# A decoder block on eight cores: the adaLN projection interleaved with the first RMSNorm, and the modulation applied in place afterwards

## What was changed

The allocations of hT and of the norm's buffers move ahead of those of the projection, and the barrier between the two stages is dropped. One loop now does both: for every second tile it adds one projection group after the statistics of the next tile and before the transposes of this one, so the 12 groups lie beside tiles 0 to 22. The evictions of the first norm are plain copies, without scale and shift. After the loop come, as before, the column matmuls, modc and the broadcasts, and then eight operations of 128 x 4096 that apply scale and shift to hT in place, four on ScalarE and four on GpSimd. The projection uses PSUM banks 6 and 7, the transposes 0 and 1. The norm within the MLP keeps scale and shift in its evictions.

```diff
+    def norm_te(xn, xnkey, dst_fn, dstkeys_fn, col0, tpb, plain=False):
...
         for k in range(8):
+            if plain:
+                P.add('act', lambda E, k=k: E.activation(out=dst_fn(k), in_=tpv[:, k, :], func=AF.Copy),
+                      reads=[PS(tpb)], writes=dstkeys_fn(k))
+                continue
...
-    for cg in range(12):
+    def p0_group(cg):
         sl = cg % 2
...
-        b = cg % 2
+        b = 6 + cg % 2
...
+    cgn = 0
+    a_stats(0)
+    for i in range(nta):
+        if i + 1 < nta:
+            a_stats(i + 1)
+        if i % 2 == 0 and cgn < 12:
+            p0_group(cgn)
+            cgn += 1
+        norm_te(xnA[i % 2], ('xn', i % 2), lambda k, i=i: hT[:, k, i * 128:(i + 1) * 128],
+                lambda k, i=i: [('hT', i, k)], 0, i % 2, plain=True)
+    while cgn < 12:
+        p0_group(cgn)
+        cgn += 1
...
-    P.barrier()
-    mem.top = mark_persist
...
+    for k in range(8):
+        hk = [('hT', i, k) for i in range(NT)]
+        gsc = modc[:, k:k + 1]
+        shc = modc[:, 8 + k:9 + k]
+        if k % 2 == 0:
             P.add('act', lambda E, k=k, gsc=gsc, shc=shc: E.activation(
+                out=hT[:, k, :], in_=hT[:, k, :], func=AF.Identity, bias=shc, scale=gsc),
+                reads=hk + ['modc'], writes=hk)
+        else:
+            P.add('pool', lambda E, k=k, gsc=gsc, shc=shc: E.tensor_scalar(
+                out=hT[:, k, :], in0=hT[:, k, :], scalar1=gsc, scalar2=shc, op0=ALU.mult, op1=ALU.add),
+                reads=hk + ['modc'], writes=hk)
```

More of the change, by code:

```diff
@@ L297, in build_program, with norm_stats @@
     mark_persist = mem.top
+    hT = mem.bf16(KC * S).rearrange('p (k t) -> p k t', k=KC)
+    mark_hT = mem.top
+    def norm_stats(src, src_keys, i, xn, xnkey, junk):
+        ssc = stat[:, 0 + (i % 64): 1 + (i % 64)]
+        msc = stat[:, 64 + (i % 64): 65 + (i % 64)]
+        rsc = stat[:, 128 + (i % 64): 129 + (i % 64)]
+        rdc = stat[:, 192 + (i % 64): 193 + (i % 64)]
+        ks = ('st', i % 64)
+        P.add('act', lambda E: E.activation(out=junk, in_=src, func=AF.Square, accum_out=ssc),
+              reads=src_keys, writes=['junk', ks])
+        P.add('dve', lambda E: E.tensor_scalar(out=msc, in0=ssc, scalar1=1.0 / D, scalar2=EPS,
+                                               op0=ALU.mult, op1=ALU.add), reads=[ks], writes=[ks])
+        P.add('act', lambda E: E.activation(out=rsc, in_=msc, func=AF.Sqrt), reads=[ks], writes=[ks])
+        P.add('dve', lambda E: E.reciprocal(out=rdc, in_=rsc), reads=[ks], writes=[ks])
+        P.add('dve', lambda E: E.tensor_scalar(out=xn, in0=src, scalar1=rdc, scalar2=None, op0=ALU.mult),
+              reads=list(src_keys) + [ks], writes=[xnkey])
@@ new lines, in norm_te @@
+    def norm_te(xn, xnkey, dst_fn, dstkeys_fn, col0, tpb, plain=False):
+        tpv = psb(tpb).rearrange('p (k t) -> p k t', k=8)
+        for k in range(8):
+            P.add('pe', lambda E, k=k: E.transpose(out=tpv[:, k, :], in_=xn[:, k * 128:(k + 1) * 128],
+                                                   identity=idb),
+                  reads=[xnkey, 'idb'], writes=[PS(tpb)])
+        for k in range(8):
+            if plain:
+                P.add('act', lambda E, k=k: E.activation(out=dst_fn(k), in_=tpv[:, k, :], func=AF.Copy),
+                      reads=[PS(tpb)], writes=dstkeys_fn(k))
+                continue
+            gsc = modc[:, col0 + k: col0 + k + 1]
+            shc = modc[:, col0 + 8 + k: col0 + 9 + k]
+            P.add('act', lambda E, k=k, gsc=gsc, shc=shc: E.activation(
+                out=dst_fn(k), in_=tpv[:, k, :], func=AF.Identity, bias=shc, scale=gsc),
+                reads=[PS(tpb), 'modc'], writes=dstkeys_fn(k))
@@ L299, in build_program, with a_stats @@
+    xt = [mem.f32(D) for _ in range(3)]
+    xnA = [mem.bf16(D) for _ in range(2)]
+    junk = mem.bf16(D)
+    def a_stats(i):
+        sl = i % 3
+        P.dma('sp', lambda E, i=i, sl=sl: E.dma_start(out=xt[sl], in_=x[i * 128:(i + 1) * 128, :]),
+              writes=[('xt', sl)])
+        norm_stats(xt[sl], [('xt', sl)], i, xnA[i % 2], ('xn', i % 2), junk)
     id32 = mem.f32(128)
@@ L363, in build_program @@
     dump('modc', modc, [128, 32], F32, ['modc'])
-    P.barrier()
-    mem.top = mark_persist
[L366 to L395, removed]
-            P.add('act', lambda E, k=k, gsc=gsc, shc=shc: E.activation(
-                out=dst_fn(k), in_=tpv[:, k, :], func=AF.Identity, bias=shc, scale=gsc),
-                reads=[PS(tpb), 'modc'], writes=dstkeys_fn(k))
```

## The computation

```python
c_act = silu(c)
mod = c_act @ w_ada + b_ada                  # 1024 -> 6 * 1024, one row per sequence
shift1, scale1, gate1, shift2, scale2, gate2 = split(mod, 6)
h = rmsnorm(x, g_norm_mix) * (1 + scale1) + shift1
proj = h @ w_in                              # 1024 -> 9728
...                                          # dilated attention and gated convolution, merged
x = x + gate1 * (merged @ w_out)
h2 = rmsnorm(x, g_norm_mlp) * (1 + scale2) + shift2
x = x + gate2 * (square(relu(h2 @ w_mlp_in)) @ w_mlp_out)
return rmsnorm(x, g_norm_final)
```

## Where the time went without the edit

| | |
|---|---|
| measured times | 2994.97 and 3266.53 us |
| the profiled execution | 2987.65 us; span 2986.1 us (2968.6 to 2986.1 over the cores) |
| busy shares of the span | TensorE 85%, VectorE 33%, ScalarE 31%, GpSimd 13% |
| first and last w_ada matmul (L328) start | 15.0 and 116.1 us |
| first x load of the norm issued | 147.5 us |
| norm over (first load of the attention stage issued) | 298.56 us |
| first attention projection matmul (L469) | 309.79 us |
| w_ada load of 2,048 KB, issue to landing | 9.6 us |
| memory traffic late in the projection | 262 to 273 GB/s in a slice |
| granted TensorE clock | 0.96 and 1.00 at 20 to 100 us, 0.50 at 140 to 300 us |

### One profiled run, no edit

How to read it: one execution, slowest core, us unless ns; L and a number is a source line. 1 busy time by engine, 2 the same in 40 slices (tenths; PEclk the granted TensorE clock), 3 DMA queues, 4 the chain that set the end, 5 groups by cost and what they waited for, 6 DMA issues and landing times.

```text
span 2986.1 us, 42376 instructions; the slowest of 8 cores (2968.6 to 2986.1 us)
## 1 busy us (share of the span) xinstructions
PE 2548.5 (85%) x14820; PEld 1407.5 (47%) x14820; DVE 993.6 (33%) x1507; ACT 916.4 (31%) x1788; POOL 392.8 (13%) x440
## 2 busy tenths in 40 slices
PE   6722899797979679998999990875999999999998
PEld 1311355454545334443444440334666667666665
DVE  0022236254452645554222220322233333333332
ACT  0089253544435411111222220002333333333332
POOL 0000100000000022212232220550100110010011
PEclk9855999998999789999999995897999999999999
DMA  7443533353310041113232108882010001001000
GB/s 225 135 127 99 67 47 52 50 70 43 47 22 4 1 43 16 17 11 28 44 45 38 34 24 239 279 273 79 29 57 29 29 38 49 29 29 58 29 29 29
DMA packets 166451, 193.69 MB, mean 65 GB/s; under 512 B 95970, under 2 KB 120674, under 8 KB 164962
## 3 DMA queue, kind: packets, MB, share of 16 engines
q1 hardware_dynamic: 68900, 149.04, 15.2%
q0 software_dynamic: 97344, 41.95, 12.5%
HBM read 189.39 MB, written 60.29 MB: 84 GB/s over the span
## 4 chain that ended last, share of the span: by engine, by line
PE 79%; DMA 8%; ACT 6%; DVE 3%; issue 2%; SPq 2%; POOL 0%; DVEq 0%; POOLq 0%; ACTq 0%
PE ps L903 15%; PE ps L922 15%; PE ps L686 11%; PE ps L469 11%; PE ps L494 6%; PE ps L758 4%; PE ps L762 4%; PE ps L766 4%; ACT big L396 3%; DMA x1s<-big 3%; DMA big<-w_ada 2%; PE ps L754 2%; PE ps L328 2%; SPq L810 2%; ACT big L378 1%
## 5 line engine op out<-in xcount | busy, mean ns | idle before, releaser
L903 PE MATMUL ps<-big 128*128 128x256 bf16 x4096 | 454.1, 273 | 24.6 <-DVE big L909 19.5
L922 PE MATMUL ps<-big 128*128 128x512 bf16 x2048 | 447.1, 379 | 0.0
L903 PEld LDWEIGHTS ps<-big 128*128 128x128 bf16 x4096 | 400.5, 98 | 79.0 <-issue 28.7
L469 PE MATMUL ps<-big 128*128 128x512 bf16 x1536 | 353.5, 383 | 14.6 <-DMA big<-w_in 14.6
L686 PE MATMUL ps<-big 128*128 128x512 bf16 x1536 | 333.6, 380 | 29.5 <-issue 29.5
L922 PEld LDWEIGHTS ps<-big 128*128 128x128 bf16 x2048 | 199.7, 98 | 234.7
L909 DVE TENSOR_TENSOR big<-ps,big 128x512 bf16<-128x512 f32 x256 | 175.5, 690 | 243.4 <-ACT big L907 243.4
L686 PEld LDWEIGHTS ps<-big 128*128 128x128 bf16 x1536 | 150.7, 98 | 212.2 <-issue 32.3
L907 ACT ACTIVATE big<-ps 128x512 f32<-128x512 f32 x256 | 150.9, 596 | 272.8 <-PE ps L903 247.8
L469 PEld LDWEIGHTS ps<-big 128*128 128x128 bf16 x1536 | 147.7, 99 | 178.0 <-issue 22.4
L834 PE MATMUL ps<-big 128*128 128x512 bf16 x512 | 119.9, 398 | 98.1 <-DMA big<-x 79.5
(11 more groups left out here) (99 smaller groups left out, 2685.7 us busy)
## 6 DMA issues: line engine op xcount, KB each, us to landing
big<-w_ada SPq DMA_DIRECT2D x12, 2048.0 KB, 9.6
big<-w_in POOLq DMA_DIRECT2D x76, 256.0 KB, 6.6
big<-x SPq DMA_DIRECT2D x32, 512.0 KB, 3.8
big<-x SPq DMA_DIRECT2D x16, 1024.0 KB, 7.1
x1s<-big SPq DMA_DIRECT2D x16, 1024.0 KB, 9.3
big<-x1s SPq DMA_DIRECT2D x16, 1024.0 KB, 5.0
out<-big SPq DMA_DIRECT2D x16, 1024.0 KB, 4.0
w1b<-w POOLq DMA_DIRECT2D x8, 1024.0 KB, 16.4
```

Source lines behind the costliest of these rows:

```text
L469: P.add('pe', lambda E, k=k: E.matmul(psf(b), lhsT=wq[ws][:, k, m, :], rhs=hT[:, k, tc * 512:(tc + 1) * 512], start=(k == 0), stop=(k == 7 ...
L903: P.add('pe', lambda E, s=s, jf=jf, jj=jj, k=k, b=b: E.matmul(psf(b)[:, jj * 256:(jj + 1) * 256], lhsT=w1s[:, k, jf * 128:(jf + 1) * 128], ...
L922: P.add('pe', lambda E, jf=jf, i=i, hs=hs, b=b: E.matmul(psf(b), lhsT=fT[:, jf, i * 128:(i + 1) * 128], rhs=w2s[:, jf, hs], start=(jf == 0 ...
```

## On the chip

Run time went down by 2.2%.

The changed kernel takes 2929.16 us in the median, the kernel before 2992.14 us: 63 us less. The ratio is 0.9778, with a 95% interval of 0.9766 to 0.979, which is 2.2% or 66 us. Medians here are over all executions, those at a lower clock included, while ratios and intervals are over the undisturbed ones alone, whose medians are 2990.8 us before and 2924.3 us after. The profiled execution took 2923.72 us, its span is 2922.2 us.

The account below looks back on a forecast made before the run. Projection bound by w_ada loads and float32 matmuls, then norm by ScalarE; overlapped, the barrier falls near 262 instead of 298.6 us. About 36 us gained, perhaps 6 given back, of 2,987.65 us: 2,958 us, range 2,925 to 3,000.

Parts of the forecast that it names:

- the likeliest class, within 2%: Whole kernel: a time within 2% of the kernel before, chance 0.90, against 0.08 faster and 0.02 slower.
- the shared stretch: Projection and norm running together: two tiles and one projection group were to take about 13.5 us.
- 11.7 us of transfer: Projection beside norm: loading 3.1 MB for two tiles and one group at 270 GB/s.
- the 1.8 us put on top: Projection beside norm: addition for two slots and issue order on one queue, giving about 13.5 us a group.
- Twelve groups counted from 15 us: Projection beside norm: all twelve projection groups, starting at 15 us, were to end near 177 us.
- Ten tiles left at 4.7 us, 47 us: Norm after the last projection group: ten tiles at ScalarE's mean 4.7 us each, ending at 224 us.
- The serial end: After the last tile: column matmuls, modc near 234 us, broadcasts near 245 us, then modulation, barrier near 262 us.
- 22 us to 17 us: Added scale and shift in place: four operations on GpSimd 22 us, four on ScalarE 17 us, beside each other.
- 6 us given back to contention: Off the gain of about 36 us at the barrier, perhaps 6 us were to be lost to contention.
- The way to slower: Projection beside norm: clock 0.50, group matmuls about 15 us, GpSimd twice as slow; about 3,015 us; slower by over 2%: 0.02.

## Afterwards

### Why the prediction was right in direction and range, and half the size

The forecast was 2,958 us, 30 us less than the 2,987.65 us of the execution that it started from, with a range from 2,925 us. Measured were 2929.16 us, 63 us less than the median before and 66 us by the ratio. The direction was right. The time lies in the range by 4 us, and the profiled execution, 2923.72 us, lies just below it, so the range held by luck; the likeliest class, within 2%, was not what came.

**The main cause of the outcome** is the overlap of the projection with the norm; a cheaper eviction comes second. Both can be read at the first load behind the barrier of the changed stage, issued at 298.56 us before and at 234.04 us after, 64.5 us earlier. With the overlap and evictions at their old price it was issued at 254.28 us, 44.3 us earlier (2951.4 us in all, ratio 0.9856); making the evictions plain copies in it brings the other 20.2 us. The 44.3 us are already net of the modulation in place, which takes 14.9 us on ScalarE behind the loop. In the other order, plain evictions and the modulation in place without any overlap brought that load to 271.80 us, 26.8 us earlier (2965.93 us in all, ratio 0.992), and the overlap then brings 37.8 us. These times are of the slowest core in one execution each; by the medians of the eight cores the gains are 65.4 us for the whole change, 44.8 us for the overlap and 26.8 us for the plain evictions. Both part runs pay the 14.9 us of modulation, and the change pays it once, so the parts would give 44.3 + 26.8 + 14.9 = 86.0 us if nothing were hidden. The 21.5 us that are missing are in the main savings of the evictions in the shared stretch, where ScalarE waits for transposes anyway: 63.1 us with evictions at their old price, 88.0 us with plain ones.

**Step by step.**

- *The shared stretch at 13.5 us a group: the right number, in part by luck.* The chain of waits shows five cycles of two groups in 134.6 us, 13.5 us a group. It is paced, as said, by two buffers and one in-order queue: the next load of w_ada is issued only after a tile's evictions and a later tile's normalisation have freed the buffer of the x load ahead of it. But the 11.7 us of transfer from which the forecast started are not the limit, as the traffic falls to between 0 and 27 GB/s in every cycle while SyncE waits for that buffer, and the 1.8 us put on top were an allowance without a row behind it. With evictions at their old price, which the forecast had in mind, a group took 14.1 us.
- *Twelve groups counted from 15 us, to 177 us: 11 us too late.* 15 us was the first projection matmul of the kernel before. The cycle begins with the load, which is issued at 4.44 us; the last group ends at 165.5 us. A cycle that includes the load has to be counted from the load.
- *Ten tiles left at 4.7 us, 47 us: the step that failed.* They took 28 us, from the end of the last group to the first column matmul at 193.72 us, with 2.92 us for a steady tile, one that repeats with no projection group beside it. Of the 19 us of the miss 12 us are the price of the eviction: with both column operands put back the same ten tiles took 40.6 us. The forecast took the mean tile of the kernel before, although the diff removes scale and shift from the eviction. In a tile of the kernel before eight evictions take 2.89 us, of the changed one 1.44 us. With both column operands put back a steady tile again took 4.38 us. The other 6 us are not the eviction: about 3 us are that 4.7 us was the whole norm over 32 tiles, its start included, where the steady tile before was 4.39 us, and about as much comes at the end, where the last tile has no square ahead of its evictions and they run beside the column matmuls.
- *What makes the eviction cheaper* is the operands and not the function: in one kernel 64 evictions of each form took 299 ns as plain copies, 380 ns with a scale column, 379 ns with a shift column and 469 ns with both. The Trainium skill, ScalarE: Activation LUTs (section What ACT_TABLE_LOAD costs), gives an activation with immediate operands 186 ns plus 0.833 ns an element and about 93 ns for each per-partition pointer operand; an estimate by it for 128 elements is 293, 386 and 479 ns. This case's traces agree within 3%. The rule could have been applied to the diff before the run.
- *The serial end, 38 us from the last tile to the barrier: right.* It was 40 us, from 193.72 to 234.04 us, with matmuls of 13.78 and 10.58 us and 14.86 us of modulation on ScalarE. GpSimd was expected to take longer than ScalarE, 22 us to 17 us; it took 14.95 us and ended 10.5 us ahead of ScalarE, off the path. The 22 us priced a long row as eight short operations of 691 ns.
- *6 us given back to contention: not seen as such.* Loads of w_ada landed in 12.1 us instead of 9.6 us and x tiles in 6.5 instead of 3.8 us, but that lies within the 13.5 us a group. The later stages take 2688.2 us against 2687.5 us.
- *The way to slower, matmuls at half clock in the shared stretch: happened in part.* From the second cycle on, the matmuls behind the wait for a load began at 0.50, so that sixteen of them took 9.1 to 10.0 us where the sixteen of the second group took 7.03 us, about 2 us in a cycle of 27 us. The rest ran at up to 1.00: the granted clock was 0.80 to 0.87 in the means from 20 to 140 us, and a projection matmul took 668 ns in the mean against 612 ns. GpSimd was not slower over long rows but faster than forecast. The 3,015 us given for this way do not follow from its terms: 15 us a group and 44 us on GpSimd put the barrier near 296 us and the time near 2,990 us.

The sum, corrected: the barrier was forecast at 262 us and came at 234.0 us. The start gives 11 us, the tiles left 19 us, the serial end takes back 2 us. With these 28 us and the 6 us of contention that did not come, the 30 us forecast become 64 us, the difference of the two profiled executions (2987.65 and 2923.72 us). By the runs, 20 of the 28 us are the cheaper eviction, 12 us of it in the tiles left and 8 us in the shared stretch: with evictions at their old price the barrier came at 254.28 us, 8 us ahead of the forecast.

What stays open is how much shorter the shared stretch would be if the w_ada loads were issued ahead of the x loads that wait; it was not tried.

### What to carry to other kernels

When a change moves work from one place to another, price the instruction that is left behind as well as the one that is added: here moving scale and shift out of 256 short evictions into eight long operations saved 46 us of ScalarE time for 15 us, and that paid without the overlap it was made for. Short activations cost mostly their fixed part: with both column operands, 128 elements a partition from PSUM took 469 ns and 4096 in SBUF took 3788 ns, by which an estimate is 0.84 ns an element, or 107 of the 469 ns. The column operands belong to what is fixed, as their 170 ns on 128 elements would be 1.3 ns an element otherwise, more than the whole 0.84. So apply per-partition scale and shift in long rows where the layout allows. Count a pipelined stretch from the issue of its first load, and take steady periods from the timeline instead of a stage's mean.

### What the runs showed of the hardware that was not expected

- Each per-partition column operand of an activation on 128 x 128 cost 80 to 90 ns, and eight in a row went from 1.44 to 2.16 to 2.88 us with none, one and two of them.
- GpSimd applied two columns to 128 x 4096 of bfloat16 in 3.75 us, about the same as ScalarE with 3.79 us. That is 0.91 ns an element of a row, where its 128 x 512 float32 form in this kernel had taken 691 ns, 1.35 ns an element.
- Projection and norm side by side kept a mean granted clock of 0.80 to 0.87, though the norm alone ran at 0.50, TensorE's lower level of 1.2 GHz. From the second cycle on, the clock was 0.50 for the first matmuls after TensorE had waited 6 to 9 us for a load, and back at 1.00, the upper level of 2.4 GHz, in the second group.
